# Query products and ranking respaced among the gathered rows, and one common wait ahead of the feed-forward output product

## What was changed

In `rank_row` the twelve ranking steps of batches 4 to 7 start at row 8 and take up eight rows, where they started at row 10 and took up six. In TensorE's loop the sixteen query products go two behind each of the first eight `v` rows; before, eight came ahead of the first row and one behind each of the first eight. In `ffn` TensorE waits, ahead of the output product, until all chunks are evacuated (`settle`) and all of `hid_ready` is there; before, it waited there for ScalarE's evacuations alone, and in the loop for 12 of the 22 chunks of `hid_ready` ahead of the first half of the depth and for all ahead of the second.

```diff
--- before.py
+++ after.py
@@ -255,7 +255,7 @@
             if m == 3:
                 return step // 2
             if m < HEADS:
-                return 10 + step // 2
+                return 8 + 2 * step // 3
             return 3 + step
 
         def slot_of(seq):
@@ -986,12 +986,11 @@
                 h = WQ_FIRST + n
                 if h < HEADS:
                     w = slot(DC)
-                    for k in range(DC):
-                        wq_matmul(w, 0, k)
                 for k in range(TOPK):
                     v_row(n, k)
                     if h < HEADS and k < DC:
-                        wq_matmul(w, 1, k)
+                        for i in range(2 * k, 2 * k + 2):
+                            wq_matmul(w, i // DC, i % DC)
                         if k == DC - 1:
                             scores_of(h)
                     if n == HEADS - 2 and k in (4, 8, 12):
@@ -1111,16 +1110,14 @@
                                        lambda k: n_lo[:, k, :], True, True, parts if p == 0 else None)
                         evac.add(2)
                 st["u"] += 2 * (FH - 1)
-                e.wait_ge(act.sem, act.value())
-                hid_first = c["hid_ready"].at + FH + 1
-                c["hid_ready"].add(FC)
+                settle()
+                need("hid_ready", c["hid_ready"].at + FC)
                 with loop(e, 2, [(done, 8), (dve, 4), (landed[0], 32), (landed[1], 32), (w_hi, 4), (w_lo, 4)]):
                     for half in range(2):
                         for kh in range(2):
                             w = split_unit(FH, whi_f)
                             if kh == 0:
                                 e.wait_ge(dve.sem, dve.value(2))
-                            e.wait_ge(S["hid_ready"], c["hid_ready"].at if kh else hid_first)
                             split_products([ps[:, 2 * half + j, :] for j in range(2)], w, FH,
                                            lambda k: hid_h[:, kh * FH + k, :], lambda k: hid_l[:, kh * FH + k, :],
                                            kh == 0, kh == 1)
```

## The computation

```python
# first block: the mixer, then the expert layer (PEER), a gate, a norm
q = (nf @ w_q).reshape(t, PEER_HEADS, D_KEY)
s1 = jnp.einsum("thd,hkd->thk", q1, sub_keys[:, 0])
s2 = jnp.einsum("thd,hkd->thk", q2, sub_keys[:, 1])
v1, i1 = lax.top_k(s1, TOPK)
v2, i2 = lax.top_k(s2, TOPK)
cand = (v1[..., :, None] + v2[..., None, :]).reshape(t, PEER_HEADS, TOPK * TOPK)
vals, ci = lax.top_k(cand, TOPK)
e1 = jnp.take_along_axis(i1, ci // TOPK, axis=-1)
e2 = jnp.take_along_axis(i2, ci % TOPK, axis=-1)
idx = (e1 * N_KEYS + e2).reshape(t, PEER_HEADS * TOPK)
...
    ug = expert_u[ib]                       # 128 rows of 1024 for each token
    act = jax.nn.gelu(jnp.einsum("td,tkd->tk", xb, ug)) * gb
    vg = expert_v[ib]
    return jnp.einsum("tk,tkd->td", act, vg)

# second block: two layers, each a mixer (gated linear attention, then latent
# attention) and a feed-forward layer of width 2816
def swiglu(h, w_in, w_out):
    gate, up = jnp.split(h @ w_in, 2, axis=-1)
    return (jax.nn.silu(gate) * up) @ w_out
```

## Where the time went without the edit

| | |
|---|---|
| median of 3 runs | 3073.1 us (3071.99 to 3074.2) |
| the profiled execution's own time | 3073.1 us |
| its span in the profile | 3071.2 us |
| TensorE (PE) busy | 2701.2 us, 88% |
| GpSimd (POOL) busy | 1867.7 us, 61% |
| VectorE (DVE) busy | 1413.6 us, 46% |
| ScalarE (ACT) busy | 625.3 us, 20% |
| chain that ended last | PE 63%, POOL 13%, DMA 13% |

### Its profile

The page is one execution under the profiler, slowest core; times in us unless marked ns, Lnnn a source line. Parts: engine busy times, 40 slices in busy tenths (PEclk is TensorE's granted clock), DMA queues, the critical chain, the costliest instruction groups (busy, mean ns, idle before and its releaser), DMA issues.

```text
span 3071.2 us, 26764 instructions
## 1 busy us (share of the span) xinstructions
PE 2701.2 (88%) x8869; PEld 1616.8 (53%) x8869; DVE 1413.6 (46%) x3069; ACT 625.3 (20%) x1280; POOL 1867.7 (61%) x1393
## 2 busy tenths in 40 slices
PE   8999998777777777777788899899999998899998
PEld 7654443332333223333333376678888644678887
DVE  6876667666666666666414402331110446221111
ACT  2222222111222121122121211411110223121101
POOL 5216677677776777677758890146665485355563
PEclk9999999899988999999999899899999997899999
DMA  6349999999999999999964351022233251122222
GB/s 202 110 144 401 405 408 405 405 400 409 409 409 388 409 409 409 394 409 409 409 255 158 98 177 42 28 82 96 96 104 101 66 179 49 42 94 96 96 94 84
DMA packets 302995, 720.39 MB, mean 235 GB/s; under 512 B 24820, under 2 KB 159906, under 8 KB 302898
## 3 DMA queue, kind: packets, MB, share of 16 engines
q0 software_dynamic: 157248, 574.69, 47.7%
q1 hardware_dynamic: 133170, 131.92, 13.3%
q10 hardware_dynamic: 12480, 12.58, 1.3%
HBM read 717.02 MB, written 2.10 MB: 234 GB/s over the span
## 4 chain that ended last, share of the span: by engine, by line
PE 63%; POOL 13%; DMA 13%; issue 6%; DVE 4%; ACT 2%; POOLq 0%; SPq 0%; DVEq 0%; ACTq 0%
PE ps L903 13%; PE ps L603 10%; PE ps L611 10%; PE ps L607 10%; DMA arena<-in_expert_u_dram,arena 9%; POOL arena L1359 7%; PE ps L868 3%; POOL work L1359 2%; PE ps L1059 2%; PE ps L549 2%; PE ps L560 2%; POOL arena L1303 2%; PE ps L817 1%; POOL arena L1300 1%; PE ps L1158 1%
## 5 line engine op out<-in xcount | busy, mean ns | idle before, releaser
L903 PE MATMUL ps<-arena 128*128 128x512 f32 x1536 | 753.4, 638 | 227.4 <-ACT arena L1671 145.2
L903 PEld LDWEIGHTS ps<-arena 128*128 128x128 f32 x1536 | 302.1, 204 | 659.5 <-issue 534.1
L2308 DVE CUSTOM_DVE_ANT_0 arena<-arena,ps 128x1024 f32<-128x1024 f32 x384 | 467.8, 1220 | 328.9 <-DMA arena<-in_expert_u_dram,arena 319.4
L1359 POOL DMA_INDIRECT arena<-in_expert_v_dram,arena x384 | 360.4, 939 | 181.1 <-issue 92.7
L1359 POOL DMA_INDIRECT arena<-in_expert_u_dram,arena x384 | 361.8, 942 | 137.8 <-issue 102.1
L1336 POOL TENSOR_TENSOR wlo<-wring,whi_f 128x2048 fp32r<-128x2048 f32 (+1 forms) x60 | 302.9, 5049 | 22.6 <-DVE n_lo L2380 11.9
L1330 POOL TENSOR_SCALAR whi_f<-wring 128x2048 fp32r<-128x2048 f32 (+1 forms) x60 | 125.6, 2093 | 275.1 <-DMA wring<-in_ffn_w_in_dram 168.1
L903 PE MATMUL ps<-work,arena 128*128 128x512 f32 x512 | 239.0, 601 | 26.0 <-DMA work<-in_expert_v_dram,arena 26.0
L607 PE MATMUL ps<-n_hi,wlo 128*128 128x512 f32 x1024 | 254.8, 391 | 0.0
L2473 DVE TENSOR_TENSOR arena<-ps,arena 128x512 f32 x44 | 30.5, 692 | 403.4 <-PE ps L611 403.4
L607 PEld LDWEIGHTS ps<-n_hi,wlo 128*128 128x128 f32 x1024 | 192.0, 188 | 41.9 <-issue 1.1
(11 more groups left out here) (321 smaller groups left out, 3672.7 us busy)
## 6 DMA issues: line engine op xcount, KB each, us to landing
wring<-in_ffn_w_in_dram SPq DMA_DIRECT2D x44, 1024.0 KB, 5.0
arena<-in_ada_w_dram POOLq DMA_DIRECT2D x36, 1024.0 KB, 5.9
wring<-in_ffn_w_out_dram SPq DMA_DIRECT2D x16, 1408.0 KB, 6.2
arena<-in_ada_w_dram ACTq DMA_DIRECT2D x12, 1024.0 KB, 6.1
wring<-in_gla_w_in_dram SPq DMA_DIRECT2D x12, 1024.0 KB, 5.3
wring<-in_w_in_dram SPq DMA_DIRECT2D x9, 1024.0 KB, 5.6
wring<-in_w_q_dram SPq DMA_DIRECT2D x8, 1024.0 KB, 16.7
arena<-in_expert_u_dram,arena POOLq DMA_INDIRECT x384, 10.6
```

Of the source, the lines that this page charges most:

```text
L903: mm = e.matmul(ps[:, 6 + q, :], diag[:, k, :], slot_of(s)[:, q * 512:(q + 1) * 512], start=(n % HEADS == 0 and k == 0), stop=last)
L1359: e.indirect_dma_start(slot_of(seq), None, table, bass.IndirectOffsetOnAxis(ap=idx_flat[:, n * TOPK + k:n * TOPK + k + 1], axis=0)).then_i ...
L2308: inc(e.tensor_tensor_reduce(slot_of(s), slot_of(s), ps[:, 4:6, :].rearrange("p a k -> p (a k)"), 1.0, 0.0, ALU.mult, ALU.add, dots[:, n % ...
```

## Timing with the edit

The kernel now needs 1.7% more time.

| | before | after |
|---|---|---|
| median | 3073.3 us, 4 runs (3072.0 to 3074.2) | 3124.7 us, 4 runs (3121.1 to 3131.6) |
| ratio | | 1.0174, 95% interval 1.0161 to 1.0186 |
| span of the profiled execution | 3071.2 us | 3126.7 us |

The changed kernel is slower by 1.7%, some 51 us.

What follows compares the result with a forecast made beforehand. TensorE was taken to pace the feed-forward stage, and DMA transfers at 402 GB/s the first row batches. 3073 us before + 13 (feed-forward) + 17 (gathers) = 3103 us, between 3083 and 3122 us.

Steps and rivals of the forecast that it cites:

- the prediction's way to a faster kernel: Gathers: the ring hides the whole delay, wider ranking spread removes hitches worth more than the bubbles; about 3066 us, chance 0.03.
- Its term, 13 us: Feed-forward output product: TensorE waits 6.0 us for the last low parts, about 12 us both layers, 13 with slower restart.
- the slower restart: TensorE behind the new feed-forward wait: raises the loss in both layers from about 12 us to 13 us.
- The longer round: First row batches: diagonals, scores, ranking, diagonals grows from 42 us to about 51 us, four times, 35 us.
- the ring was to hide 17 to 21 us of it: Gathers: the ring's eight rows ahead hide some 17 to 21 us of 35 us, leaving 17 us of loss.

## Review

### Why the prediction had the direction right and the time too low

**The main cause of the outcome.** The respaced query products are the main cause. The diagonals, the query products behind them, the scores, VectorE's ranking and the next diagonals form a round, which sets the pace of four batches of gathered rows, and it grew from 43.3 to 51.7 us. The query products respaced alone cost 26 us (16 to 37), the gathers ending 28.0 us late, of the 32.3 us in the changed kernel. The earlier ranking alone cost nothing and gained nothing (ratio 1.0002, 0.9988 to 1.0016): the hitches that it was to take out, in the prediction's way to a faster kernel, brought no time. It cost nothing though it doubled VectorE's wait for scores from 19.4 to 38.2 us; only where the round sets the pace does it cost something, 4.3 us in all (from scores to diagonals 19.9 us in place of 17.9 us). With both parts in but the ranking freed of the wait for new scores, the gathers lost 8.1 us, not 32.3 us: three quarters of the loss go through the round. Gathers (32.3 us) and feed-forward layers (16.6 us) make 48.9 of the 51 us; the rest stays open.

**The direction and the feed-forward layers.** The prediction said that the new wait holds TensorE in each feed-forward layer for the 6.0 us until the last low parts are there, and that nothing makes up for it. The waits measured 6.17 and 6.28 us, and the wait alone, with nothing else changed, cost 16 us (10 to 23). Its term, 13 us, was sized too small: the slower restart was given 1 us for both layers, without a row for it, and the 22 products behind the wait took 2.51 and 1.64 us longer than the 5.15 us of before. In layer 0 the granted clock was 0.50, the lower level (1.2 GHz), just behind the wait. 16.6 us is the size. The Trainium skill, "TensorE: Matmul & The Clock Gate", Part 1, What's actually happening, says that the array's clock is throttled by default and that activity releases it; the trace agrees, 0.50, 0.79 and 1.00 in three stretches of 4 us behind the wait.

**The longer round.** The prediction estimated that the round grows from 42 to 51 us, four times, 35 us in all. The trace has 43.3 and 51.7 us on average and 33.5 us in all. This part held. The eight query products that TensorE had made while it waited for the diagonals came behind them; it stood idle for 5.9 us in their place.

**What failed: the ring was to hide 17 to 21 us of it.** GpSimd gathers the rows of the experts into a ring of 16 slots. The prediction took eight rows ahead in this ring as that much slack and left 17 us of loss. In the end 1.2 us were hidden and 32.3 us lost; 1.2 us is less than the same figure differs between kernels with the same gathers (1.7 us): the diagonals of batch 5 came 33.5 us late and the gathers ended 32.3 us late. With only two of the four rounds lengthened, 20.2 us of lateness cost 19.4 us. The ring did take up the first longer round, 50.1 us, in which the transfers ran on at 405 GB/s. Then they fell to 326, 340 and 316 GB/s. In the second round, by my estimate, 10 us of transfers were lost (51.93 us at 326 in place of 405 GB/s), while the round itself was 8.0 us longer than before (51.93 against 43.97 us): what the ring had taken up was given back.

What held the gathers were slots of `v` rows. GpSimd issues `u` and `v` gathers alternately in one stream, and 45.4 us of its waits in the four rounds ended with a `v` row on TensorE, 0.9 us with a `u` row on VectorE, though VectorE stood 80.3 us waiting for scores. Behind late diagonals the transfers went at the pace of TensorE's `v` rows with their query products: 3.43 us a row, in which a pair of gathers (1.05 MB) makes 306 GB/s; one such stretch shows 297 GB/s. These slower rows don't do it by themselves: with the ranking freed of its wait, the same rows at 3.43 us ran beside transfers at 409 GB/s. TensorE had no time to catch up either, as it was busy 167.12 of the 173.22 us of the same rounds before. What a larger ring would have hidden is not shown; no run has one.

### What to carry to other kernels

Work that fills an engine's wait for something else can be free where it stands; behind the event that ends the wait it lengthens every round that passes through the event. A buffer's slots hide a delay once; when the delay comes back in every round, ask whether any engine can win the time back in between. Before counting all slots as slack, look at what the issuing engine's waits already end with: when two kinds of transfer share one issue order, the kind whose slots come back last counts. A doubled wait on an engine that is off the limiting chain can cost nothing, as with the ranking here.

### What the runs showed of the hardware that was not expected

About half of the wait in the feed-forward layer comes from one slow instruction, the first of the last two subtractions for `hid_l`. On VectorE one such subtraction has a median of 688 ns; the two of the last pair in layer 0 took 4.65 us before and 4.44 us after (3.83 us of it the first), while GpSimd's subtraction `wlo` ran from 2319.71 to 2325.87 us in the kernel after. The product just ahead, which reads PSUM and `arena`, took its usual 0.69 us beside the same GpSimd instruction. The Trainium skill, "GPSIMD Engine Reference", 1. Specifications, says that GpSimd shares its SBUF interfaces with VectorE and contends with instructions that have two SBUF inputs; the trace agrees, as the subtraction has two inputs in SBUF, and its pair ended at 2327.02 us, 1.15 us behind the end of `wlo`. In layer 1 of the kernel after the pair took 4.54 us and ended 1.15 us behind `wlo` too. No run took that GpSimd instruction away.
